# The second block's 32 remaining wide fp32 weight units as products of split parts, its first gates emptied raw, and short products padded to 128 rows

### Which function is being tuned?

```python
n = rmsnorm_2(h, norm_mix[l])                       # 272 x 1024
parts = jnp.split(n @ w_in[l], offsets, axis=-1)
c_q, c_kv, k_pe, gq, gk, gv, ga, gg, gate_a, gate_b = parts
y_a = mla_branch(c_q, c_kv, k_pe, ...)              # 8 heads; q and k are normed per head,
                                                    # scores = q_nope.k_nope (128) + q_pe.k_pe (64 values)
y_b = gla_branch(gq, gk, gv, ga, gg, ...)           # ends in  o * silu(gg)
mix = sigmoid(gate_a) * (y_a @ w_o_mla[l]) + sigmoid(gate_b) * (y_b @ w_o_gla[l])
h = h + mix @ w_out[l]
```

### What was edited?

The four groups of units become split products; their ACT rounding and DVE subtraction are placed two units ahead of use. Each such unit needs one ACT and one DVE instruction that were not there. To this end DVE gets slots in the two norms, ahead of the ropes and in attention where it calls for these subtractions. gg and the first four tiles of gate_a are copied raw from PSUM; one Silu over all of gg and one Tanh over the four follow later. The rotated key is written into two half-zeroed copies so that its product has 128 rows, and the values and probabilities of the 16 meta keys are zero-padded to 128 rows. Buffers are moved to make room.

```diff
-        tile("gv", u, None, std_pairs(u, n2), P, TM, "act", gv_take(i))
+        split_tile("gv", u, None, *n2_parts, TM, "act", gv_take(i))
...
-    group2("gg", silu_g, None, nT, T, make=lambda d: take_func(d, ACT.Silu))
-    group2("gate_a", sgate_a, None, nT, T, make=take_gate)
-    group2("gate_b", sgate_b, None, nT, T, make=take_gate)
+    group3("gg", silu_g, None, n2T_parts, T)
+    gg_taken = taken["act"]
+    RAW_GATES = 4
...
+    def take_gate_a(dst):
+
+        made_gates.append(dst)
+        return take_copy(dst) if len(made_gates) <= RAW_GATES else take_gate(dst)
+    group3("gate_a", sgate_a, None, n2T_parts, T, make=take_gate_a)
+    group3("gate_b", sgate_b, None, n2T_parts, T, make=take_gate)
...
+            elif unit in units["gv"][:SPLIT_LEAD]:
+                split_at.setdefault(group_of["ukv_v"][3 * units["gv"].index(unit)], []).append(j)
...
-            if kind == "pe":
+            if kind == "dve":
+                take_tiles("dve", eng, gv_tile[i:i + 1])
+            elif kind == "pe":
...
+    kn_fill = pieces([group_of["gg"][2:], group_of["gate_a"][:2]], HEADS)
+
     def decay_in_kn(dve, g):
+        take_tiles("dve", dve, kn_fill[g])
...
+                eng.wait_ge(S("pads_zeroed"), 2)
+                for side, rows in enumerate((slice(0, HEAD), slice(HEAD, P))):
+                    ins = eng.tensor_tensor(self.apart[rows, side, :], dst[rows, :], self.tmp[rows, :], ALU.add)
...
-                    mm = eng.matmul(it["out"], it["v"](x), self.pt[0:w, m % 2, x * P:(x + 1) * P], start=(x == 0),
+                    mm = eng.matmul(it["out"], it["v"](x), self.pt[:, m % 2, x * P:(x + 1) * P], start=(x == 0),
...
-                scores=[(qnope_n[:, h, q], knope_n[:, h, :]), (qpe_rot[rows, h // 2, q], kpe_rot[rows, :])],
+                scores=[(qnope_n[:, h, q], knope[:, h, :]), (qpe_rot[:, h // 2, q], kpe_pair[:, h % 2, :])],
...
-                v=lambda x, h=h: v2[0:KT2[x][1], x, h * P:(h + 1) * P],
+                v=lambda x, h=h: v2(x)[:, h * P:(h + 1) * P],
...
+        if i == 1:
+            act.wait_ge(S("taken_act"), gg_taken + RAW_GATES)
+            raw = sgate_a[:, 0:RAW_GATES, :]
+            act.activation(raw, raw, ACT.Tanh, scale=0.5).then_inc(S("raw_gates_made"), 1)
...
     def act_gla_out(act):
+        act.wait_ge(S("taken_act"), gg_taken)
+        act.activation(silu_g, silu_g, ACT.Silu).then_inc(S("silu_made"), 1)
...
+            take_tiles("dve", dve, group_of["ukv_v"])
             twice.dve_once(dve)
             norm_qn.dve(dve)
             norm_qpe.dve(dve)
+            take_tiles("dve", dve, group_of["gg"][:2])
             dve_gla_decay(dve)
             norm_kn.dve(dve)
             dve.wait_ge(S("consts2_loaded"), 16)
+            take_tiles("dve", dve, group_of["gate_a"][2:4])
```

More of the change, by code:

```diff
@@ L406, in build @@
     qpe, qpe_rot = named("qpe", 4, T), A2.take(4, T)
-    knope, knope_n = named("knope", HEADS, TM), named("knope_n", HEADS, TM)
-    v2_flat = named("v2", 3 * D)
-    v2 = v2_flat.rearrange("p (a d) -> p a d", a=3)
+    knope = named("knope", HEADS, TM)
+    named("n2_hi", KD, TM)
+    mixed_area = named("mixed", 3 * D)
+    v2_ab = arena[:, arena_at("n2"):arena_at("n2") + 2 * D].rearrange("p (a d) -> p a d", a=2)
     attn2 = named("attn2", HEADS, T)
@@ L431, in build, with v2 @@
     A2.take(2, TM)
+    A2.take(2, TM)
+    kpe_pair = gv_rows
+    v2_c = arena[:, arena_at("ckvn_lo"):arena_at("ckvn_lo") + D]
+    def v2(x):
+        return v2_ab[:, x, :] if x < 2 else v2_c
     def parted(name, start, *shape):
         return place(name, [P, *shape], F32R, at=arena_base + starts2[start])[0]
-    n2_hi, n2_lo = parted("n2_hi", "knope_n", KD, TM), parted("n2_lo", "v2", KD, TM)
+    n2_hi, n2_lo = parted("n2_hi", "n2_hi", KD, TM), parted("n2_lo", "mixed", KD, TM)
     cqn_hi, cqn_lo = parted("cqn_hi", "cq", 3, T), parted("cqn_lo", "cqn", 3, T)
@@ L441, in build @@
     og_hi = parted("og_hi", "n2", KD, T)
-    mixed2_hi, mixed2_lo = parted("mixed2_hi", "qnope", KD, T), parted("mixed2_lo", "v2", KD, T)
+    mixed2_hi, mixed2_lo = parted("mixed2_hi", "qnope", KD, T), parted("mixed2_lo", "mixed", KD, T)
     gla_root = qpe_rot.rearrange("p (n h) t -> p n (h t)", n=2)
@@ L448, in build @@
     whi_early, _ = place("whi_early", [P, WHI, UNIT], F32R, at=s_at)
+    whi_x, _ = place("whi_x", [P, UNIT], F32R, at=arena_base + starts2["cq"] + GLA_HEADS * (T + META + P) + 2 * GLA_HEADS)
+    assert starts2["cq"] + GLA_HEADS * (T + META + P) + 2 * GLA_HEADS + UNIT <= starts2["qnope"] - 2 * TM
+    whi_y, _ = place("whi_y", [P, UNIT], F32R, at=gbuf_at + G2.at)
+    assert G2.at + UNIT <= 10240 + 4 * P
+    whi_z, _ = place("whi_z", [P, UNIT], F32R, at=s_at + 3 * UNIT)
     whi_a, _ = place("whi_a", [P, 1, UNIT], F32R, at=gbuf_at + whi_first)
@@ L471, in build @@
     o_gla, og_n = over("knope", (KD, T), (KD, T))
-    mixed2 = v2_flat[:, 0:KD * T].rearrange("p (k t) -> p k t", k=KD)
+    mixed2 = mixed_area[:, 0:KD * T].rearrange("p (k t) -> p k t", k=KD)
     def con1_(name):
@@ L553, in whi @@
             return whi_front[:, j % WHI, :]
+        if split_units[j] < units["gate_a"][0]:
+            return whi_early[:, j % WHI, :]
+        if split_units[j] < units["gate_b"][0]:
+            return (whi_x, whi_y, whi_z)[(split_units[j] - units["gate_a"][0]) % 3][:, :]
         if split_units[j] < units["wo_mla"][0]:
-            return whi_early[:, j % WHI, :]
+            return (whi_x, whi_y)[(split_units[j] - units["gate_a"][0]) % 2][:, :]
         m = (split_units[j] - units["wo_mla"][0]) % WHI
@@ L835, in build, with v2_take, f @@
     KT2 = [(0, P), (P, P), (T, META)]
+    def v2_take(dst, n):
+        def f(kind, eng, src):
+            if n < P:
+                eng.wait_ge(S("pads_zeroed"), 1)
+            return eng.copy(dst, src)
+        return f
     for half, u in enumerate(units["ukv_v"]):
@@ L838, in build @@
             pairs = [(ckvn[:, k, a:a + n], slot(u)[:, k * 512:(k + 1) * 512]) for k in range(2)]
-            tile("ukv_v", u, None, pairs, n, 512, "act", take_copy(v2[0:n, t, half * 512:(half + 1) * 512]))
+            tile("ukv_v", u, None, pairs, n, 512, "act", v2_take(v2(t)[0:n, half * 512:(half + 1) * 512], n))
     v2_taken = taken["act"]
@@ L849, in build @@
     for i, u in enumerate(units["gv"]):
-        tile("gv", u, None, std_pairs(u, n2), P, TM, "act", gv_take(i))
+        split_tile("gv", u, None, *n2_parts, TM, "act", gv_take(i))
         gv_tile.append(len(tiles) - 1)
         gv_seq.append(taken["act"])
-    group2("gg", silu_g, None, nT, T, make=lambda d: take_func(d, ACT.Silu))
-    group2("gate_a", sgate_a, None, nT, T, make=take_gate)
-    group2("gate_b", sgate_b, None, nT, T, make=take_gate)
+    group3("gg", silu_g, None, n2T_parts, T)
+    gg_taken = taken["act"]
+    RAW_GATES = 4
+    made_gates = []
+    def take_gate_a(dst):
[3 more added lines that the diff above has]
+    group3("gate_b", sgate_b, None, n2T_parts, T, make=take_gate)
     gates2_taken = taken["act"]
@@ L861, in f @@
                 eng.wait_ge(S("taken_act"), gates2_taken)
+                eng.wait_ge(S("raw_gates_made"), 1)
             return eng.scalar_tensor_tensor(mixed2[:, n, :], sgate_a[:, n, :], 1.0, src, ALU.add, ALU.mult)
@@ L981, in gv_fill @@
                     act_gv_keep(eng, 0)
-        if g == len(GV_GROUPS) - 1:
+        if g == len(GV_GROUPS) - 1 and kind != "dve":
             if kind == "pe":
@@ L1457, in build @@
     norm_qn = Norm(qnope, sq2, HEADS, T, flat_groups(HEADS), ones, P, rs2, [("taken_act", uq_taken), ("norm_summed", 7)],
-                   lambda k: v_("qn_nope"), dst=lambda k: qnope_n[:, k, :], done="qn_ready", beside=gv_fill)
+                   lambda k: v_("qn_nope"), dst=lambda k: qnope_n[:, k, :], done="qn_ready", beside=gv_fill, amid=lambda dve, g: gv_fill("dve", dve, g))
     norm_qpe = Norm(qpe, hin[:, 0:4, :], 4, T, flat_groups(4), blk64, 64, rs2, [("taken_act", uq_taken)],
-                    lambda k: v_("qn_pe"), dst=lambda k: qpe[:, k, :], done="qpe_ready", beside=lambda kind, eng, g: gv_fill(kind, eng, HEADS + g))
+                    lambda k: v_("qn_pe"), dst=lambda k: qpe[:, k, :], done="qpe_ready", beside=lambda kind, eng, g: gv_fill(kind, eng, HEADS + g),
+                    amid=lambda dve, g: gv_fill("dve", dve, HEADS + g))
+    kn_fill = pieces([group_of["gg"][2:], group_of["gate_a"][:2]], HEADS)
     def decay_in_kn(dve, g):
+        take_tiles("dve", dve, kn_fill[g])
         if g == 0:
@@ L1471, in build @@
     norm_kn = Norm(knope, sq2, HEADS, TM, flat_groups(HEADS), ones, P, rs2, [("taken_act", uk_taken), ("norm_summed", 19)],
-                   lambda k: v_("kn_nope"), dst=lambda k: knope_n[:, k, :], done="kn_ready", fill=pieces([group_of["gg"][2:], group_of["gate_a"][:2]], HEADS),
+                   lambda k: v_("kn_nope"), dst=lambda k: knope[:, k, :], done="kn_ready", fill=kn_fill,
                    beside=fades_in_kn, amid=decay_in_kn)
@@ L1508, in dve_silu @@
```

(22 more changed lines are left out.)

### What does the profiler show before the change?

The page is one execution under the profiler, slowest core; times in us unless marked ns, Lnnn a source line. Parts: engine busy times, 40 slices in busy tenths (PEclk is TensorE's granted clock), DMA queues, the critical chain, the costliest instruction groups (busy, mean ns, idle before and its releaser), DMA issues.

```text
span 2274.7 us, 47667 instructions
## 1 busy us (share of the span) xinstructions
PE 2235.4 (98%) x15260; PEld 2034.5 (89%) x15260; DVE 1694.7 (75%) x3689; ACT 1297.8 (57%) x2725; POOL 438.8 (19%) x266
## 2 busy tenths in 40 slices
PE   8999999999999999999999999999999999999999
PEld 3788899999999888888978779999999999888888
DVE  4686778888889777777658555768888889777777
ACT  3477555555577555555547334555555587555554
POOL 0000000767672000000000000000766772000000
PEclk9999999999999999999999999999999999999999
DMA  8777445777754666666454324545777755666665
GB/s 330 255 238 244 166 151 183 185 180 182 184 140 131 217 213 213 213 213 210 146 176 157 102 84 140 194 158 185 183 180 183 185 131 151 212 214 211 215 211 171
DMA packets 191116, 422.84 MB, mean 186 GB/s; under 512 B 54288, under 2 KB 88336, under 8 KB 190624
## 3 DMA queue, kind: packets, MB, share of 16 engines
q1 hardware_dynamic: 150112, 413.73, 55.4%
q0 software_dynamic: 36864, 0.15, 4.4%
q10 hardware_dynamic: 4032, 7.64, 0.9%
HBM read 403.48 MB, written 17.96 MB: 185 GB/s over the span
## 4 chain that ended last, share of the span: by engine, by line
PE 92%; DVE 4%; ACT 2%; DMA 1%; issue 1%; POOL 0%; SPq 0%; DVEq 0%; ACTq 0%; POOLq 0%
PE ps L2016 20%; PE ps L896 14%; PE ps L898 14%; PE ps L897 14%; PE ps L2017 10%; PE ps L921 10%; PE ps L2325 3%; PE ps L1649 1%; PE ps L1627 1%; DMA ring<-stream 1%; PE ps L1941 1%; PE ps L2048 1%; DVE ring_lo L592 1%; ACT arena L657 1%; PE ps L1641 1%
## 5 line engine op out<-in xcount | busy, mean ns | idle before, releaser
L2016 PE MATMUL ps<-csplit,hl 128*128 128x512 f32 x2048 | 712.0, 393 | 4.4 <-issue 1.8
L2249 POOL DMA_INDIRECT gates<-gbuf,picks_at x256 | 436.4, 1705 | 959.6 <-issue 528.4
L896 PE MATMUL ps<-hsplit,hl 128*128 128x256 f32 x2048 | 582.4, 284 | 0.0
L898 PE MATMUL ps<-hsplit,hl 128*128 128x256 f32 x2048 | 579.5, 283 | 0.0
L897 PE MATMUL ps<-hsplit,hl 128*128 128x256 f32 x2048 | 579.4, 283 | 0.0
L2017 PE MATMUL ps<-csplit,hl 128*128 128x256 f32 x2048 | 571.1, 279 | 0.0
L2092 ACT CAST hl<-ring 128x512 fp32r<-128x512 f32 x562 | 343.2, 620 | 298.1 <-PE ps L898 296.0
L2095 DVE TENSOR_TENSOR hl<-ring,hl 128x512 fp32r<-128x512 f32 x562 | 385.9, 692 | 123.2 <-ACT hl L2092 102.4
L2016 PEld LDWEIGHTS ps<-csplit,hl 128*128 128x128 f32 x2048 | 384.2, 188 | 92.1 <-issue 3.7
L2432 DVE TENSOR_TENSOR hl<-ring,hl 128x512 fp32r<-128x512 f32 x508 | 351.1, 692 | 70.4 <-ACT hl L2422 57.5
L897 PEld LDWEIGHTS ps<-hsplit,hl 128*128 128x128 f32 x2048 | 393.1, 192 | 0.0
(11 more groups left out here) (374 smaller groups left out, 3163.8 us busy)
## 6 DMA issues: line engine op xcount, KB each, us to landing
ring<-stream SPq DMA_DIRECT2D x675, 512.0 KB
s_area<-stream SPq DMA_DIRECT2D x48, 512.0 KB, 5.1
gates<-zeros SPq DMA_DIRECT2D x32, 512.0 KB, 5.0
gring<-gates SPq DMA_DIRECT2D x256, 64.0 KB, 4.1
gates<-gbuf,picks_at POOLq DMA_INDIRECT x256
arena<-xc ACTq DMA_DIRECT2D x2, 1024.0 KB, 15.6
arena<-keys ACTq DMA_DIRECT2D x2, 1024.0 KB, 7.6
gbuf<-consts ACTq DMA_DIRECT2D x1, 1120.0 KB, 5.1
```

Source lines behind the costliest of these rows:

```text
L896: pe.matmul(out_ap, w[0], m[0], start=start, stop=False)
L898: return pe.matmul(out_ap, w[0], m[1], start=False, stop=stop)
L2016: pe.matmul(ps[:, bank, :], w_hi, m_both, start=start, stop=False)
L2249: pool.indirect_dma_start(out=cells, out_offset=bass.IndirectOffsetOnAxis(ap=picks_at[:, i, c:c + 1], axis=0), in_=gates[:, i, c:c + 1], i ...
```

### How fast was the old version?

| what | value |
|---|---|
| median of three runs (lowest, highest) | 2287.05 us (2276.75, 2288.35) |
| profiled execution, its own time | 2276.48 us |
| its span | 2274.7 us |
| PE busy | 2235.4 us (98%) |
| DVE busy | 1694.7 us (75%) |
| ACT busy | 1297.8 us (57%) |
| the chain that ended last: PE, DVE, ACT | 92%, 4%, 2% |

### Did it help?

The kernel needs nearly the same time, 0.48% more.

The changed kernel takes 2299.85 us (median of 16 runs, 2292.35 to 2307.64); the kernel before took 2288.6 us in 16 runs on the same chips (2276.75 to 2297.35). The ratio is 1.0048 with a 95% interval of 1.0036 to 1.006: about 11 us slower.

A forecast was written before the change was run, and what follows sets the result against it. The prediction took TensorE's chain of waits to bound attention and a nearly full VectorE the norms before it. 12 us lost in the norms and 13 gained in attention gave no change that counts, 2285 us, range 2272 to 2298.

The forecast's parts named there:

- The norms, forecast 12 us longer: Norms before attention: about 20 VectorE subtractions of 1.22 us, 24 us, end them 10 to 15 us later, 12 in the sum.
- some 16 us of waits: Queries' norm to attention: VectorE now waits some 16 us; only a part can be filled, since engines work in order.
- TensorE's shorter units would not show: Norms: they end 10 to 15 us later although TensorE has 12 us less to do in them.
- Attention, forecast 13 us shorter: Attention, chain of waits through TensorE alone: gains about 13 us, 7 from shorter units and 6 to 7 from padding.
- the added subtractions would fit: Attention: VectorE, busy for 30.55 of 57 us, still has room for its added subtractions.
- the 7 us for its twelve shorter units: Attention: twelve split units, each 0.6 us shorter on TensorE (3.45 to about 2.85 us), save 7 us.
- The padding of short products to 128 rows, forecast 0.4 us an item: Attention's score and value passes: padding gives back 0.4 us, the price of changing row counts, in 16 items: 6 to 7 us.
- Behind attention, forecast as nothing: After attention: the prediction gives no term; its sum holds only 12 us lost in the norms and 13 gained in attention.
- The strongest slower way that the prediction named: Norms' round trips leave VectorE's waits: all 24 us added, attention returns only 7; 2304 us. Slower by over 0.5%: chance 0.18.
- The table loads that ScalarE shed: Keys' norm: fewer ScalarE table loads remove some waits but do not shorten VectorE's own work; no size given.

### Why was the prediction wrong?

It forecast 2285 us and no change that counts, as a loss of 12 us in the norms ahead of attention against a gain of 13 us in attention; measured were 2299.85 us and a loss of about 11 us. (12 lost and 13 gained make 2286 rather than 2285 us; that decides nothing.)

The main cause of the slowdown is VectorE's own time for the 20 weight subtractions ahead of attention. VectorE had been busy for 71.83 of 89.70 us there and now is for 95.29 of 105.20, so the stretch grew by 15.5 us. With these subtractions cut from 1024 to 64 columns and the roundings, the number of passes and their order as in the changed kernel, it took 93.1 us and the kernel 2285.04 us; with the units ahead of attention left in fp32, it took 91.3 us and the kernel 2286.17 us. Both kernels are level with the one before.

- **The norms, forecast 12 us longer.** The mechanism was right: VectorE was nearly full, some 24 us came in (23.5 measured), and only a part of its waits could be filled. The size was off by 3.5 us, 15.5 instead of 12: the sum took 12 of some 16 us of waits as filled, and it was 8 (idle time 17.9 to 9.9 us). That TensorE's shorter units would not show there was right too: its busy time fell by 5.5 us (12 were counted; the mean granted clock fell from 1.00 to 0.95 meanwhile) and the stretch grew.
- **Attention, forecast 13 us shorter.** This is the step that failed. Attention runs in 16 items, twelve of them with one of the weight units as filler for TensorE (PE). The stretch took 7.4 us less, 102.9 to 95.5. The prediction read a chain of waits that runs through PE alone, with VectorE busy for half of the time, as room on the other engines: the added subtractions would fit, and the added roundings on ScalarE had no price at all. It took busy shares for slack. In the trace of the kernel before, ScalarE's copy of the turned (transposed) probabilities ended at 1272.17 us and the value products that need it began at 1272.29: 0.12 us of slack. In the changed kernel ScalarE makes eight of its roundings between the end of a unit on PE and that copy, since the weights of these units share two buffers. There the value products wait for ScalarE, and the item stays at 7.05 us; three items with a unit and without a rounding in that place take 6.03 to 6.05. With all units left in fp32 and the rest of the change in place, attention took 94.9 us: the 7 us for its twelve shorter units, a term of the sum, were worth nothing.
- **The padding of short products to 128 rows, forecast 0.4 us an item.** An item without a unit fell from 3.58 to 2.81 us, 0.77, and with all units left in fp32 an item with a unit from 7.05 to 6.66, 0.39, as the value products wait for ScalarE there. In that kernel attention gained 8.0 us, from the padding and the gates copied raw together, where the sum had 6 to 7 us for the padding. So this term was near the mark as a total, and with the raw gates it made the whole gain of attention.
- **Behind attention, forecast as nothing.** It grew by 2.4 us. The table load of the late Silu and the Silu itself (1.28 and 1.92 us) stand on ScalarE ahead of the rounding for the next output unit, which begins 3.1 us into the stretch instead of 0.8. PE waits for 1.76 us there that it did not wait before; with all units left in fp32 and the Silu still late it waits for 1.75 us. No run puts the Silu back alone, so the rest of the 2.4 us is not traced.

The sum of the stretches, 15.5 - 7.4 + 2.4, is 10.5 us, against 11.25 between the medians. The strongest slower way that the prediction named, VectorE's waits staying as they are with attention returning only 7 us, came half true: 8 us of the waits were filled, and attention returned 7.4. That the 7.4 lies near the 7 is luck, as the units it was counted for gave none of it.

The length of the subtraction follows a formula, too. The Trainium skill, page "VectorE: DVE Perf Modes", section "The TRN2 errata — SBUF-src ops pay a fixed extra latency per instruction", gives an fp32 tensor_tensor add of N columns (N+151)/0.96 ns, by which 1024 columns are estimated at 1224 ns. The trace agrees for the subtraction: 1224 ns on average before the change, and 1.16 to 1.23 us each after it. At the measured 1.2 us a unit costs VectorE twice what it saves PE (0.6 us).

The table loads that ScalarE shed brought nothing in the norms. It made 20 of them there before the change and 5 after it, at 1283 ns each, so 19 us went away, but the roundings took their place (ScalarE busy for 50.19 us before, 48.41 after), and VectorE set the stretch. The Trainium skill, page "ScalarE: Activation LUTs", section "What ACT_TABLE_LOAD costs", has about 1283 ns for such a load; the trace agrees to the nanosecond.

### What carries over to other kernels?

Before work moves from one engine to another, look in that stretch for the engine's idle time, not at its share of the whole span, and count only the part of it that the new work can reach in order. Here VectorE was idle for 17.9 us ahead of attention, and the new work filled 8 of them. A chain that runs through one engine says nothing of the slack of the others: measure when each operand was ready against when it was used. Here 0.12 us of slack on ScalarE became the next limit after the first gain. An instruction in a stream that is worked through in order has a price by its place as well as by its length: ahead of the copies the rounding cost 1.0 us in an item with a unit, and behind them it held up the subtraction that follows it, at 1.95 us in the short item after that.

### What did the runs show of the hardware?

With the padding more came back than the short products themselves had lost. In an item without a unit (four 272-column score passes, six value passes, eight level passes) the score passes fell from 1.11 to 0.92 us and the value passes from 1.05 to 0.67, which was expected, but the eight level products behind them, 128x128 by 128x128 before and after, also fell from 1.09 to 0.89 us. The kernel with all units left in fp32 has the same three times, so the split is not what shortened them. No run here took the padding out alone or padded the two kinds of products one by one, so that it is the padding, and which of the two slowed the level products, stays open.
